# Weight remainders from GpSimd to VectorE in a two-block fp32 kernel, with V products added up in PSUM

## The chip, the cores and the metric

The kernel runs on one core of a Trainium2 chip, as one program. The metric is the device time of one execution in microseconds.

## The reference

Two network blocks run one behind the other on a sequence of 512 tokens of width 1024, all in float32. The first has two layers (gated linear attention, latent attention, each with a SwiGLU). The second ends in `peer`, and only that part is touched here:

```
q = (hc @ w_query).reshape(PEER_CHUNK, PEER_HEADS, PEER_KEY_DIM)
s1, s2 = products of the halves of q with keys_1 and keys_2       # 128 keys each
v1, i1 = lax.top_k(s1, 16);  v2, i2 = lax.top_k(s2, 16)
cand = v1[..., :, None] + v2[..., None, :]                        # 16 x 16
top_s, pos = lax.top_k(cand, 16)                                  # 8 heads
experts = take_along_axis(i1 * 128 + i2, pos);  gate = softmax(top_s)
act = gelu(einsum('chkd,cd->chk', expert_u[experts], hc))
out = einsum('chk,chkd->cd', gate * act, expert_v[experts])
```

There are 16384 experts of width 1024, eight heads, and sixteen experts a head and token. In the end `x = x + gate2 * peer(h2)` and a last norm.

## The kernel before

**Two ways through the experts.** For 448 of the 512 tokens (`ND`) the kernel computes every expert densely: `act = gelu(U h)` for 128 blocks of 128 experts, then a gate matrix that is zero for experts not chosen, then `V` as another 128 blocks. For the first 64 tokens (`GT`) it gathers the rows of the chosen experts: 64 gathers of 128 rows from `u_rows` (a dot product each on VectorE, `dve_dot`) and 64 from `v_rows` (`dve_row`, a weighted addition).

**Blocks, splits and the ring.** Every weight block is 128 x 1024 in float32. It is loaded to `raw`, ScalarE makes `w_hi` (rounded to fp32r, `act_hi`, line 668), and the remainder `w_lo = raw - w_hi` is formed by GpSimd in four pieces of 256 columns (`split`, line 613). TensorE then does 24 matmuls (three for each 128 columns, line 2010). `RING` is 4: `raw`, `w_hi` and `w_lo` have four slots. `act_hi` of block m waits until TensorE has finished block m-4 (`blk_done`), TensorE waits for `lo_done`, and SP loads block m when the remainder of block m-4 is there.

**The U stage.** Blocks 0 to 51 run in a loop. Beside them VectorE routes (`dve_router`): a loop over four token tiles with 21 steps each, in which `dve_top16` finds maxima and indices of 16 lists of 128 and then 8 lists of 256, and one-hot products pick the indices. A step waits for its own end (`own_d.link`). Then ScalarE takes the exponential (line 1160, after its work for block 51), VectorE finishes the softmax and `t_ix`, and TensorE transposes. Blocks 56 to 111 run beside the one-hots: for each block VectorE makes four one-hot products of eight tokens (lines 1902 to 1906) and TensorE sixteen short matmuls, which build the gate matrix; ScalarE copies it to `w_st`, and it goes to DRAM. ScalarE writes each block's `g_act` to DRAM as well. Blocks 112 to 127 come last. In the last eight of these VectorE and ScalarE make the first group of gated activations (`gated(0, k)`). ScalarE's order for k is: split of block 123+k, `wa_hi` of k, `g_act` of block 120+k.

**The V stage.** It has `NG` = 16 groups of eight blocks. The group's operand is `wa_hi`, `wa_lo` (two buffers): `gated(g, k)` multiplies `e_g` (activations) by `e_w` (gates, one buffer of 1.79 MB, loaded group by group once the last product of the group before has read it) to `e_t`, ScalarE rounds it to `wa_hi`, VectorE forms `wa_lo`. While TensorE works on block k of group g, VectorE makes `gated(g+1, k)`, and then `add(g, k)` adds the finished bank times a gate to `x`. ScalarE's order for index n = 8g+k is: split of block n+3, then `wa_hi`.

```
for g in range(NG - 1):
    for k in range(GE):
        gated(g + 1, k, (g + 1) % 2)
        add(g, k)
```

GpSimd's program holds all remainders from block 5 of the kernel on, and its gathers stand between them. The sum of the gathered V rows lies in `pa` (four PSUM banks), is moved to `t_sum`, and eight matmuls with `t_sel` fold its halves.

Of the kernel before, what the change touches and what calls it, by code (L numbers as in the profile page):

```python
# [32 lines left out]
P = 128  # L33
# [39 lines left out]
U_FIRST, U_GATES = 56, 56  # L73
U_LAST = NK - U_FIRST - U_GATES
# [17 lines left out]
    ("query", 16), ("expert_u", 128), ("expert_v", 128),  # L92
# [65 lines left out]
def two_blocks(nc, A, out):  # L158
# [167 lines left out]
    t_sum = ar("t_sum", 80 * K, [D])  # L326
# [4 lines left out]
    t_sel = at("t_sel", rstd_off + 1536, [GT])  # L331
# [5 lines left out]
    act_dram = nc.dram_tensor("expert_act", [NK, P, ND], F32, kind="Internal").ap()  # L337

# [254 lines left out]
    V_FROM, V_DOTS = 26, 32  # L593
# [9 lines left out]
    def rows_by(v):  # L603

        return min(ROWS, max(0, v - V_DOTS) * 3 // 4)

    def pool_program(pool):
# [12 lines left out]
        gates = M0["expert_u"] + U_FIRST  # L620
# [3 lines left out]
        u_rows, v_rows = A["u_rows"], A["v_rows"]  # L624
        issued = {"u": 0, "v": 0}

        def gather_u():
            j = issued["u"]
            issued["u"] += 1
            if j >= U_SLOTS:  # L630
                pool.wait_ge(row_used, j - U_SLOTS + 1)
            nc.gpsimd.indirect_dma_start(out=t_row[j % U_SLOTS][:, :], out_offset=None, in_=u_rows,
                                         in_offset=bass.IndirectOffsetOnAxis(ap=t_ix[:, j:j + 1], axis=0))\
              .then_inc(u_in[j % U_SLOTS], 16)

        def gather_v():
            j = issued["v"]
            issued["v"] += 1
            if j >= V_SLOTS:
                pool.wait_ge(row_used, ROWS + j - V_SLOTS + 1)  # L640
            nc.gpsimd.indirect_dma_start(out=t_out[j % V_SLOTS][:, :], out_offset=None, in_=v_rows,
                                         in_offset=bass.IndirectOffsetOnAxis(ap=t_ix[:, j:j + 1], axis=0))\
              .then_inc(v_in[j % V_SLOTS], 16)

        for m in range(gates // RING * RING, last):
            split(m, m % RING)
            b = m - gates
            if b == 1:
                pool.wait_ge(row_ready, 2)
                pool.wait_ge(rt_mm, 1)  # L650
                for _ in range(U_SLOTS):
                    gather_u()
            late = 1 if b < U_GATES else 4
            if b >= 2 and issued["u"] < min(ROWS, U_SLOTS + dots_by(b - late)):
                gather_u()
            v = m - M0["expert_v"]
            if v >= V_FROM and issued["v"] < min(ROWS, V_SLOTS + rows_by(v - 5)):
                gather_v()
# [686 lines left out]
    def dve_add(bank, gate, k, norm, first=0):  # L1345

        TA = slice(first, S // 2)
# [6 lines left out]
        nc.vector.scalar_tensor_tensor(out=x[:, k, first:], in0=bank[:, first:], scalar=gate, in1=x[:, k, first:],  # L1354
# [480 lines left out]
    def dve_router(dve):  # L1835
        v = nc.vector

        def step(ins):
            own_d.link(dve, ins)

# [47 lines left out]
        v.tensor_tensor(t_sel[:, :], ident[:, 0:GT], ident[:, GT:2 * GT], ALU.add)  # L1888
# [7 lines left out]
        for n in range(ND // OHT):  # L1896
# [728 lines left out]
```

## Time and profile before

| | |
|---|---|
| median of 3 runs | 2981.24 us (2977.86 to 2984.52) |
| the profiled execution | 2986.69 us, its span 2984.9 us |
| TensorE matmuls busy | 2862.8 us, 96% |
| VectorE busy | 1869.4 us, 63% |
| ScalarE busy | 1116.4 us, 37% |
| GpSimd busy | 1941.8 us, 65% |
| remainders on GpSimd (line 613) | 2016 pieces, 923 ns each, 1796 us |
| mean granted TensorE clock | 0.986 |

Matmuls are pipelined and their ends are modelled: a busy TensorE isn't at its peak, and their starts tell more than their lengths. Line 2010 is a helper through which all matmuls go, so tiles tell them apart: `ps<-h_hi,w_hi` and its kin are U blocks, `ps<-wa_hi,w_hi` V blocks, `pa<-oh_gate,oh_key` one-hots. Times in a row are microseconds from the start of the span, then the length.

### The profile page before, as it was taken

The numbers are of one execution on the slowest core, as the hardware profiler recorded it, in microseconds if no ns is written. First come the engines' busy times: TensorE is split into PE (matmuls) and PEld (weight loads), VectorE is DVE, ScalarE is ACT, GpSimd is POOL, SyncE is SP. The second block draws the span as 40 slices with busy tenths as digits, with TensorE's granted clock in tenths as the row PEclk, the third lists the DMA queues.
The fourth block names the chain that finished last, engine by engine and source line by source line (L and its number), as shares of the span: only waits on it lengthen the run. The fifth ranks groups of instructions, "written<-read, shape, count | busy, mean of one in ns | idle before, by whom it ended". The sixth has DMA issues, their size and how long they took to land.

```text
span 2984.9 us, 43150 instructions
## 1 busy us (share of the span) xinstructions
PE 2862.8 (96%) x14606; PEld 2448.7 (82%) x14606; DVE 1869.4 (63%) x2910; ACT 1116.4 (37%) x1499; POOL 1941.8 (65%) x2148
## 2 busy tenths in 40 slices
PE   7899999999999999999999999999998999998888
PEld 5677888777788878787789999889998888888887
DVE  7957555234445541797408995999935666766763
ACT  5554222246442223334324334655643222322322
POOL 2635776654167765786456777768867887776763
PEclk9999999999999999999999999999999999999999
DMA  8315555522145553232233445878775777677671
GB/s 333 120 37 214 196 192 165 164 85 84 36 135 193 192 183 105 86 102 78 77 107 115 159 153 165 286 262 288 280 281 193 268 263 243 240 269 244 231 253 64
DMA packets 184385, 532.76 MB, mean 178 GB/s; under 512 B 17377, under 2 KB 79585, under 8 KB 182497
## 3 DMA queue, kind: packets, MB, share of 16 engines
q1 hardware_dynamic: 143584, 402.44, 40.5%
q0 software_dynamic: 18432, 67.12, 6.6%
q10 hardware_dynamic: 22272, 61.98, 5.3%
q8 instruction: 53, 0.87, 0.1%
q14 instruction: 44, 0.35, 0.0%
HBM read 470.65 MB, written 60.82 MB: 178 GB/s over the span
## 4 chain that ended last, share of the span: by engine, by line
PE 39%; POOL 22%; issue 21%; DVE 11%; DMA 4%; ACT 2%; SPq 0%; POOLq 0%; ACTq 0%; DVEq 0%
PE ps L2010 36%; POOL w_lo L613 22%; DMA e_g<-expert_act 3%; PE pa L2010 3%; DVE oh_gate L1906 2%; DVE e_t L1946 2%; DVE pa L1925 1%; DVE wa_lo L1949 1%; ACT wa_hi L1207 1%; DVE t_row L1915 1%; DVE oh_key L1903 1%; DVE oh_hit L1902 0%; DVE ada L1279 0%; DVE x L1354 0%; DMA cols<-in_cols 0%
## 5 line engine op out<-in xcount | busy, mean ns | idle before, releaser
L613 POOL TENSOR_TENSOR w_lo<-raw,w_hi 128x256 fp32r<-128x256 f32 x2016 | 1796.2, 923 | 961.8 <-ACT w_hi L668 958.1
L2010 PE MATMUL ps<-h_hi,w_hi 128*128 128x512 f32 (+1 forms) x2392 | 917.5, 384 | 13.5 <-ACT h_hi L763 4.0
L2010 PE MATMUL ps<-h_hi,w_lo 128*128 128x512 f32 (+1 forms) x2392 | 908.4, 380 | 0.0
L2010 PE MATMUL ps<-h_lo,w_hi 128*128 128x512 f32 (+1 forms) x2392 | 886.4, 379 | 0.0
L668 ACT ACTIVATE w_hi<-raw 128x1024 fp32r<-128x1024 f32 x509 | 538.5, 1059 | 685.0 <-PE ps L2010 527.1
L2010 PEld LDWEIGHTS ps<-h_hi,w_hi 128*128 128x128 f32 x2392 | 450.5, 188 | 90.2 <-issue 8.8
L2010 PEld LDWEIGHTS ps<-h_hi,w_lo 128*128 128x128 f32 x2392 | 450.3, 188 | 68.6 <-issue 0.2
L2010 PEld LDWEIGHTS ps<-h_lo,w_hi 128*128 128x128 f32 x2392 | 450.0, 188 | 68.4 <-issue 0.7
L2010 PE MATMUL ps<-wa_hi,w_hi 128*128 128x448 f32 x1024 | 384.0, 375 | 54.0 <-DVE wa_lo L1949 52.3
L2010 PE MATMUL ps<-wa_lo,w_hi 128*128 128x448 f32 x1024 | 381.8, 373 | 0.0
L2010 PE MATMUL ps<-wa_hi,w_lo 128*128 128x448 f32 x1024 | 381.1, 372 | 0.0
L2010 PEld LDWEIGHTS ps<-wa_hi,w_hi 128*128 128x128 f32 x1024 | 197.2, 193 | 76.2 <-issue 47.8
L1354 DVE SCALAR_TENSOR_TENSOR x<-ps,mod,x 128x448 f32<-128x448 f32 (+1 forms) x162 | 112.0, 693 | 227.3 <-PE ps L2010 227.2
L1949 DVE TENSOR_TENSOR wa_lo<-e_t,wa_hi 128x448 fp32r<-128x448 f32 x128 | 178.3, 1393 | 113.6 <-ACT wa_hi L1207 112.3
L1279 DVE CUSTOM_DVE_ANT_0 ada<-ada,cvec 128x1024 f32<-128x1024 f32 x144 | 225.2, 1594 | 31.2 <-DMA ada<-in_ada 26.8
L1207 ACT ACTIVATE wa_hi<-e_t 128x448 fp32r<-128x448 f32 x128 | 74.0, 578 | 387.1 <-DVE e_t L1946 384.8
L2010 PEld LDWEIGHTS ps<-wa_hi,w_lo 128*128 128x128 f32 x1024 | 197.0, 192 | 17.7
L2010 PEld LDWEIGHTS ps<-wa_lo,w_hi 128*128 128x128 f32 x1024 | 197.1, 193 | 17.4
L1946 DVE TENSOR_TENSOR e_t<-e_g,e_w 128x448 f32<-128x448 f32 x128 | 106.0, 828 | 118.2 <-DMA e_g<-expert_act 117.5
L1124 ACT ACTIVATE g_act<-ps 128x448 f32<-128x448 f32 x128 | 69.9, 546 | 257.7 <-PE ps L2010 256.1
L1613 DVE TENSOR_TENSOR f_pr<-f_sg,ps 128x512 f32<-128x512 f32 x44 | 30.3, 688 | 214.2 <-PE ps L2010 207.0
L1906 DVE TENSOR_TENSOR oh_gate<-oh_hit,r_gate 128x1024 f16<-128x1024 f16 x112 | 155.9, 1430 | 0.0
(376 smaller groups left out, 3312.5 us busy)
## 6 DMA issues: line engine op xcount, KB each, us to landing
ada<-in_ada SPq DMA_DIRECT2D x144, 512.0 KB, 8.8
raw<-in_expert_u SPq DMA_DIRECT2D x128, 512.0 KB
raw<-in_expert_v SPq DMA_DIRECT2D x128, 512.0 KB
raw<-in_ffn_in SPq DMA_DIRECT2D x88, 512.0 KB
expert_act<-g_act ACTq DMA_DIRECT2D x128, 224.0 KB
gate_matrix<-w_st ACTq DMA_DIRECT2D x14, 2048.0 KB
e_w<-gate_matrix SPq DMA_DIRECT2D x16, 1792.0 KB
e_g<-expert_act SPq DMA_DIRECT2D x128, 224.0 KB
```

Of the source, the lines that this page charges most:

```text
L613: last = nc.gpsimd.tensor_tensor(w_lo[:, k, c:c + 256], raw[:, k, c:c + 256], w_hi[:, k, c:c + 256].bitcast(F32), ALU.subtract)
L668: nc.scalar.activation(w_hi[:, k, :], raw[:, k, :], ACT.Copy).then_inc(hi_done, 1)
L1124: nc.scalar.activation(g_act[:, k % 2, :], ps[:, (T + k) % RING, GT:], ACT.Gelu_apprx_tanh)\
L1207: nc.scalar.activation(wa_hi[:, b, k, :], e_t[:, :], ACT.Copy).then_inc(wa_h, 1)
L1279: return nc.vector.tensor_tensor_reduce(out=w, in0=w, in1=cvec[:, :], scale=1.0, scalar=0.0, op0=ALU.mult, op1=ALU.add, accum_out=dst).the ...
L1354: nc.vector.scalar_tensor_tensor(out=x[:, k, first:], in0=bank[:, first:], scalar=gate, in1=x[:, k, first:], op0=ALU.mult, op1=ALU.add).th ...
L1613: nc.vector.tensor_tensor(f_pr[:, :], f_sg[:, q, :], ps[:, (T + 2 * q + 1) % RING, :], ALU.mult)\
L1903: v.tensor_tensor(oh_key[:, b, :, :, :], column, key2, ALU.is_equal)
L1906: ins = v.tensor_tensor(oh_gate[:, b, a, :, :, :], oh_hit[:, b, :, :, :], parts[a], ALU.mult)
L1946: v.tensor_tensor(e_t[:, :].rearrange("p (t k) -> p t k", k=WTOK), e_g[:, k % 4, :].rearrange("p (t k) -> p t k", k=WTOK), e_w[:, :, k, :] ...
L1949: v.tensor_tensor(wa_lo[:, b, k, :], e_t[:, :], wa_hi[:, b, k, :].bitcast(F32), ALU.subtract).then_inc(wa_done, 1)
L2010: return nc.tensor.matmul(out, a, b, start=start, stop=stop_)
```

## The change

GpSimd's program ends its remainders with U block 3 (`U_BEGUN` = 4); behind them it has only the gathers. VectorE forms all others, 1024 columns in one instruction, at places written into its own order: 48 of them in the routing, whose loop over token tiles is unrolled (one after every 1.75 steps, twelve a tile), blocks 52 to 55 behind it, one in each one-hot group, one ahead of each step of the last sixteen U blocks, and in the V stage one in each `gated`, between the product and `wa_lo`, for the block two ahead. The V products are no longer added to `x` block by block: the eight output tiles add up in eight PSUM banks over all sixteen groups, and `x` gets them once at the end. The gathered V rows add up in SBUF, and their sum goes by a matmul into the first 64 columns of the same banks. ScalarE's program and SP's are as before.

```
-        gates = M0["expert_u"] + U_FIRST
+        gates = M0["expert_u"] + U_BEGUN
         with pool.Fori(2, gates // RING) as i:
...
-        for m in range(gates // RING * RING, last):
-            split(m, m % RING)
...
+        pool.wait_ge(blk_done, M0["expert_v"])
+        for j in range(ROWS):
...
         def step(ins):
             own_d.link(dve, ins)
+            n = steps["done"] = steps["done"] + 1
+            for b in range((n - 1) * U_ROUTED // 84, n * U_ROUTED // 84 if n <= 84 else 0):
+                dve_remainder(dve, M0["expert_u"] + U_BEGUN + b)
...
-        with dve.Fori(0, TT) as i:
-            own_d.begin(i, 21)
+        for i in range(TT):
...
         v.memset(r_z[:, :, :, :], 0.0).then_inc(top_done, 1)
+        for b in range(U_BEGUN + U_ROUTED, U_FIRST - 2):
+            dve_remainder(dve, M0["expert_u"] + b)
...
+            if n:
+                dve_remainder(dve, M0["expert_u"] + U_FIRST + n - 1)
             for j in range(dots_by(n), dots_by(n + 1)):
                 dve_dot(dve, j)
...
+    def dve_remainder(dve, m):
+        if m < M0["end"]:
+            if m == M0["expert_u"] + U_BEGUN:
+                dve.wait_ge(lo_done, m)
+            dve.wait_ge(hi_done, m + 1)
+            nc.vector.tensor_tensor(w_lo[:, m % RING, :], raw[:, m % RING, :], w_hi[:, m % RING, :].bitcast(F32), ALU.subtract)\
+              .then_inc(lo_done, 1)
...
                             e_w[:, :, k, :], ALU.mult).then_inc(wa_t, 1)
-            dve.wait_ge(wa_h, val(GE * g + k + 1, 2 * GE))
+            if n is not None:
+                dve_remainder(dve, n)
+            dve.wait_ge(wa_h, GE * g + k + 1)
             v.tensor_tensor(wa_lo[:, b, k, :], e_t[:, :], wa_hi[:, b, k, :].bitcast(F32), ALU.subtract).then_inc(wa_done, 1)
...
+        gates = M0["expert_u"] + U_FIRST
+        for b in range(U_GATES, U_BLOCKS):
+            dve_remainder(dve, gates + b - 1)
+            if b == U_BLOCKS - GE:
+                dve.wait_ge(wb_mm, OH_FREE + ND // 4)
+                v.tensor_tensor(t_sel[:, :], ident[:, 0:GT], ident[:, GT:2 * GT], ALU.add)
+            if b >= U_BLOCKS - GE:
+                gated(0, b - (U_BLOCKS - GE), 0, None)
             for j in range(dots_by(b), dots_by(b + 1)):
                 dve_dot(dve, j)
-        dve.wait_ge(tile_free, T)
+        for n in (-1, 0, 1):
+            dve_remainder(dve, m + n)
         for g in range(NG - 1):
             for k in range(GE):
-                gated(g + 1, k, (g + 1) % 2)
-                add(g, k)
                 n = GE * g + k
+                gated(g + 1, k, (g + 1) % 2, m + n + 2)
...
+        v.tensor_tensor(t_sum[0][:, :], t_sum[0][:, :], t_sum[1][:, :], ALU.add).then_inc(row_ready, 1)
+        for k in range(GE):
+            dve_remainder(dve, m + GE * (NG - 1) + k + 2)
         for k in range(GE):
             dve_squares(dve, 7, k - 1)
-            add(NG - 1, k, None, 7)
+            add(k)
...
-                out = pe_bank(pe, T + n, i, 2 * GE)
+                out = v_bank[k][:, GT:]
                 for e in range(GE):
-                    last = unit(out[:, GT:], (m + n) % RING, e * P, wa_hi[:, g % 2, e, :], wa_lo[:, g % 2, e, :], e == 0, e == GE - 1)
-                last.then_inc(blk_done, 1)
+                    first, last = g == 0 and i is None, g == NG - 1
+                    done = unit(out, (m + n) % RING, e * P, wa_hi[:, g % 2, e, :], wa_lo[:, g % 2, e, :],
+                                first and e == 0, last and e == GE - 1)
+                if last:
+                    pe.wait_ge(row_ready, 3)
+                    done = mm(v_bank[k][:, 0:GT], t_sum[0][:, k * P:(k + 1) * P], t_sel[:, :], True, True)
+                done.then_inc(blk_done, 1)
```

## Rows read from the trace of the kernel before

**Rows 1.** The page's part 4: the chain that ended last, by line

```profile
PE ps L2010 36%; POOL w_lo L613 22%; DMA e_g<-expert_act 3%; PE pa L2010 3%; DVE oh_gate L1906 2%; DVE e_t L1946 2%; DVE pa L1925 1%; DVE wa_lo L1949 1%; ACT wa_hi L1207 1%; DVE t_row L1915 1%; DVE oh_key L1903 1%; DVE oh_hit L1902 0%; DVE ada L1279 0%; DVE x L1354 0%; DMA cols<-in_cols 0%
```

**Rows 2.** Stretches: length; busy (count) of PE, PEld, DVE, ACT, POOL; clock; DMA

```profile
1581.00:1810.00 229.00, 229.00 (x1132) 212.26 (x1131) 223.24 (x869) 76.52 (x95) 173.02 (x187) 1.00 0.47 150
1853.80:2188.10 334.30, 329.75 (x2241) 298.90 (x2240) 323.39 (x301) 197.42 (x223) 255.73 (x270) 0.99 0.80 276
...
2265.80:2314.70 48.90, 39.88 (x193) 35.71 (x191) 28.81 (x34) 13.84 (x18) 32.84 (x35) 0.97 0.62 211
2314.70:2973.70 659.00, 610.85 (x2897) 557.27 (x2898) 422.77 (x454) 186.59 (x237) 473.87 (x548) 0.96 0.67 232
2625.00:2695.00 70.00, 70.00 (x340) 63.60 (x339) 46.05 (x50) 21.38 (x27) 53.05 (x62) 1.00 0.68 240
2715.00:2785.00 70.00, 70.00 (x347) 64.85 (x347) 46.18 (x50) 21.02 (x27) 54.51 (x63) 1.00 0.68 239
```

**Rows 3.** The chain in order of time: start, length, what, count

```profile
1579.19 252.94 PE ps L2010 x1248
...
2018.34 4.91 PE ps L2010 x24
...
2024.19 4.91 PE ps L2010 x24
```

**Rows 4.** VectorE in order of time, V stage: start, length, line, [idle before]

```profile
2523.32 1.10 DVE L1946 TENSOR_TENSOR e_t<-e_g,e_w 128x448 f32<-128x448 f32 x1
...
2536.47 0.63 DVE L1946 TENSOR_TENSOR e_t<-e_g,e_w 128x448 f32<-128x448 f32 x1 [8.51 <-DMA e_g<-expert_act]
...
2878.38 5.40 DVE L1949 TENSOR_TENSOR wa_lo<-e_t,wa_hi 128x448 fp32r<-128x448 f32 x1 [0.64 <-ACT wa_hi L1207]
```

**Rows 5.** GpSimd in order of time beside the last row of rows 4

```profile
2877.81 5.49 POOL L613 TENSOR_TENSOR w_lo<-raw,w_hi 128x256 fp32r<-128x256 f32 x8
```

**Rows 6.** TensorE in order of time after a stop in the V stage

```profile
2400.49 0.74 PE L2010 MATMUL ps<-wa_hi,w_hi 128*128 128x448 f32 x1 [3.62 <-DVE wa_lo L1949]
...
2401.39 0.57 PE L2010 MATMUL ps<-wa_hi,w_lo 128*128 128x448 f32 x1
...
2401.77 0.57 PE L2010 MATMUL ps<-wa_hi,w_hi 128*128 128x448 f32 x1
```

**Rows 7.** One line's instructions, five early remainders: min/median/max ns

```profile
L1393 DVE TENSOR_TENSOR w_lo<-raw,w_hi x5: 1221/1226/1226, 20.9 to 54.4; 128x1024 fp32r<-128x1024 f32 x5
```

**Rows 8.** VectorE in order of time, routing: start, step 11's end, end

```profile
1581.07 1.76 DVE L1853 COPY r_w<-r_s 128x2048 f32 x1
...
1617.63 0.16 DVE L1844 COPY r_wait<-consts 128x1 f32<-128x1 f32 x1
...
1810.13 0.11 DVE L1872 MEMSET r_z<- 128x64 f32 x1 [0.25 <-DVE r_i L1869]
...
1836.40 0.69 DVE L1877 TENSOR_REDUCE r_z<-r_i 128x32 f32<-128x512 f32 x1 [26.16 <-ACT r_i L1160]
```

**Rows 9.** Groups of VectorE from 1581 to 1812: count | busy, mean ns

```profile
L1867 DVE TENSOR_TENSOR r_oh<-r_oh,r_ixf 128x2048 f32<-128x2048 f32 x8 | 21.7, 2711 | 0.3
L1866 DVE TENSOR_TENSOR r_oh<-r_kf,consts 128x2048 f32<-128x2048 f32 x8 | 19.6, 2450 | 0.3
```

**Rows 10.** One tile's instructions, one-hot products: min/median/max ns

```profile
L1906 DVE TENSOR_TENSOR oh_gate<-oh_hit,r_gate x112: 676/1220/6442, 1849.5 to 2178.9; 128x1024 f16<-128x1024 f16 x112
```

**Rows 11.** ScalarE in order of time in the last eight U blocks

```profile
2231.95 0.55 ACT L1124 ACTIVATE g_act<-ps 128x448 f32<-128x448 f32 x1 [1.96 <-PE ps L2010]
...
2232.98 1.06 ACT L668 ACTIVATE w_hi<-raw 128x1024 fp32r<-128x1024 f32 x1 [0.48 <-ACT g_act L1124]
...
2233.95 0.56 ACT L1207 ACTIVATE wa_hi<-e_t 128x448 fp32r<-128x448 f32 x1
```

**Rows 12.** VectorE in order of time, last U blocks and first of V

```profile
2234.54 0.80 DVE L1949 TENSOR_TENSOR wa_lo<-e_t,wa_hi 128x448 fp32r<-128x448 f32 x1 [2.64 <-ACT wa_hi L1207]
...
2281.13 0.63 DVE L1946 TENSOR_TENSOR e_t<-e_g,e_w 128x448 f32<-128x448 f32 x1 [14.94 <-DMA e_g<-expert_act]
```

More of the change, by code:

```diff
@@ L325, in two_blocks @@
     t_out = [at(f"t_out{i}", h_off + 4 * K * i, [D]) for i in range(V_SLOTS)]
-    t_sum = ar("t_sum", 80 * K, [D])
+    t_sum = [at(f"t_sum{i}", h_off + 4 * K * (V_SLOTS + i), [D]) for i in range(2)]
     t_ix = at("t_ix", rstd_off + 512, [ROWS], U32)
@@ L337, in two_blocks @@
     act_dram = nc.dram_tensor("expert_act", [NK, P, ND], F32, kind="Internal").ap()
+    v_bank = [pa[:, k, :] for k in range(4)] + [ps[:, k, :] for k in range(4)]
     def col(name, i, rows=P):
@@ L623, in pool_program @@
                 split(i * RING + k, k)
[L624 to L629, printed above, removed]
+        for m in range(gates // RING * RING, gates):
+            split(m, m % RING)
+        pool.wait_ge(row_ready, 2)
+        pool.wait_ge(rt_mm, 1)
+        for j in range(ROWS):
             if j >= U_SLOTS:
                 pool.wait_ge(row_used, j - U_SLOTS + 1)
[L632 removed]
+            nc.gpsimd.indirect_dma_start(out=t_row[j % U_SLOTS][:, :], out_offset=None, in_=A["u_rows"],
                                          in_offset=bass.IndirectOffsetOnAxis(ap=t_ix[:, j:j + 1], axis=0))\
               .then_inc(u_in[j % U_SLOTS], 16)
[L636 to L638 removed]
+        pool.wait_ge(blk_done, M0["expert_v"])
+        for j in range(ROWS):
             if j >= V_SLOTS:
                 pool.wait_ge(row_used, ROWS + j - V_SLOTS + 1)
[L641 removed]
+            nc.gpsimd.indirect_dma_start(out=t_out[j % V_SLOTS][:, :], out_offset=None, in_=A["v_rows"],
                                          in_offset=bass.IndirectOffsetOnAxis(ap=t_ix[:, j:j + 1], axis=0))\
               .then_inc(v_in[j % V_SLOTS], 16)
[L645 to L658 removed]
     own_a, own_d = Own(act_own), Own(dve_own)
@@ L1343, in dve_scaled, with dve_add @@
             dve_lo(dve, n, k)
-    def dve_add(bank, gate, k, norm, first=0):
-        TA = slice(first, S // 2)
+    def dve_add(bank, gate, k, norm):
         if k == DT - 1 and norm in HALVED:
@@ L1353, in dve_add @@
             return
-        nc.vector.scalar_tensor_tensor(out=x[:, k, first:], in0=bank[:, first:], scalar=gate, in1=x[:, k, first:],
+        nc.vector.scalar_tensor_tensor(out=x[:, k, :], in0=bank, scalar=gate, in1=x[:, k, :],
                                        op0=ALU.mult, op1=ALU.add).then_inc(tile_free, 1)
@@ L1887, in dve_router @@
         v.tensor_copy(t_ix[:, :], t_dot[:, :]).then_inc(row_ready, 1)
-        v.tensor_tensor(t_sel[:, :], ident[:, 0:GT], ident[:, GT:2 * GT], ALU.add)
+        for b in range(U_FIRST - 2, U_FIRST):
+            dve_remainder(dve, M0["expert_u"] + b)
         v.tensor_copy(iota_t[:, :, :], bc(iota, 2, 2))
@@ L1931, in dve_peer, with gated @@
         m, T = M0["expert_v"], T0["expert_v"]
[L1932 to L1934 removed]
+        def gated(g, k, b, n, i=None):
             def val(n, per):
[L1937 removed]
+                return n
             if k == 0:
@@ L2479, in pe_peer @@
         group(NG - 2)
-        pe.wait_ge(row_ready, 3)
-        for k in range(DT):
-            last = mm(pa[:, 0, k * GT:(k + 1) * GT], t_sum[:, k * P:(k + 1) * P], t_sel[:, :], True, True)
-        last.then_inc(row_mm, 1)
         group(NG - 1)
```

59 lines of the change are left out of this document (23 added, 36 removed).

## The prediction

> **What bounds the kernel now.** I read the page first. The chain that ended last is TensorE's, but 22% of it is GpSimd's weight remainders [rows 1], so I cut the part that changes into stretches and asked in each whose wait ends last.
>
> In the routing stretch TensorE runs without a gap: U blocks 0 to 51 are 1248 matmuls in 252.94 us, 4.86 us a block [rows 3], while VectorE is busy 223 of 229 us [rows 2]. VectorE has no room there, and nobody waits for it. Once it is done it sits idle for 26 us until ScalarE's exponential [rows 8]. That idle time is all the slack it has.
>
> In the one-hot stretch a block and its one-hot matmuls take 5.85 us when TensorE sets the pace [rows 3], so 56 need 327.8 us; the stretch is 334.3 [rows 2]. The 6.5 us are waits for one-hots: VectorE's products take 0.68 us alone, 1.22 in the middle and up to 6.4 beside GpSimd [rows 10].
>
> The V stage is where TensorE waits. Its last fifteen groups take 659 us [rows 2], 43.9 a group. Two undisturbed stretches of 70 us hold 340 and 347 matmuls [rows 2]: the step from matmul to matmul has two values, 2% apart. With the U stage's 4.86 us as the lower, a block costs 4.86 to 4.96, a group 38.9 to 39.7, and 120 blocks 583 to 595 us. The rest is this loop: the last gated product of a group ends at 2524.4, the next load of e_w may start, and the next product starts 12.05 us later [rows 4]; then come eight products, each with a wa_lo, an x addition and often a row. Some are stretched: a wa_lo that takes 0.63 us alone (an e_t of equal size does [rows 4]) takes 5.40 behind eight remainders of GpSimd in a row, 5.49 us [rows 4, 5]. After such a stop TensorE also runs slower: following one of 3.6 us its step is 0.38 us instead of 0.20 [rows 6], the lower clock, for some nine matmuls, about 1.6 us lost.
>
> **The change, part by part.**
>
> *A remainder on VectorE.* Five early blocks are done so already, at 1.226 us each [rows 7]. Back to back, VectorE instructions overlap by some 0.07 us at most, so I take 1.2, with 1.16 and 1.23 as bounds.
>
> *The routing.* Four tiles take 1581.07 to 1810.13, 57.3 us each [rows 8]. Added are 12 x 1.2 = 14.4 us a tile. Given back is what GpSimd took: the eight products of L1867 show 2.71 us where the same shape should need about 2.29 (1.226 plus 1024 more elements at the slope from 448 elements in 0.63 to 1024 in 1.226), and L1866 averages 2.45 [rows 4, 7, 9]. That is 3.4 + 1.3 us, and I allow 4 more for the small casts, sums and loop registers: 8.5 in all, bounds 0 and 12. A tile becomes 57.3 - 2.1 + 14.4 = 69.6 us, and in it TensorE needs only 12 x 4.86 = 58.4. VectorE becomes the bound. The remainders are spread by step count, not by time: the first eleven steps of a tile take 1617.63 - 1581.07 = 36.6 us and get six of them, so TensorE runs dry there, while in the short steps behind it catches less than it lost. The last block that can be late is 45, whose remainder follows step 11 of tile four: 1581.1 + 3 x 69.6 + 36.6 - 0.8 + 6 x 1.2 = 1832.9. Blocks 45 to 51 then run in 7 x 4.86 = 34.0 us, to 1866.9, against 1832.1 before [rows 3]. **+35 us**, bounds +30 (1.16 and 12) and +43 (1.23 and 0). The lower clock after the gaps falls mostly where TensorE would wait anyway. Behind it nothing is added: VectorE ends the routing near 1860, before block 51 does, so the exponential, the softmax and the transposes follow block 51 as before, and the remainders of 52 to 55 fit in VectorE's former 26 us of idle time.
>
> *One-hots.* A group costs VectorE 4 x 0.68 + 1.2 + 0.75 x 1.2 (three dots in four groups, priced at the same 1024 elements) = 4.8 us, below 5.85. TensorE sets the pace: of 6.5 us I take back 6, bounds 2 and 6.5.
>
> *The last eight U blocks.* This is the step that I think decides. The loop puts gated(0, k) behind the remainder of block 119+k and ahead of that of block 120+k. gated ends with wa_lo, which waits for ScalarE's wa_hi; ScalarE, whose order is unchanged, makes wa_hi(0, k) after the split of block 123+k, and that waits until TensorE has finished block 119+k (RING is 4). So the remainder of 120+k can't start until block 119+k is over and a whole chain has run behind it. The rows give the chain: from g_act's start at 2231.95 to the split at 2232.98, to wa_hi at 2233.95, to wa_lo at 2234.54 is 2.59 us [rows 11, 12]; then wa_lo 0.63 and the remainder 1.2. That is 4.4; g_act starts about 0.2 after TensorE could have gone on (a record of 0.37 us against a step of 0.20, an estimate). 4.65 us x 8 = 37. Two of the eight also have a dot between, 2.4 us. Before, GpSimd made these remainders beside it and the stretch had no gap. Each stop is longer than the 3.6 us one that was followed by nine slow matmuls [rows 6], so 8 x 1.6 = 13 more. **+53 us**, bounds 40 (full clock throughout) and 66 (twice the slow matmuls). Behind the waiting VectorE stand the remainder, SP's load of the block four later (it waits for lo_done) and TensorE.
>
> The clock in this step is worth a second look. Rows show one slow spell after one stop of 3.6 us [rows 6]. The Trainium skill (TensorE: Matmul & The Clock Gate, section "HAM oscillation — how this bites in real kernels") says that a wait which recurs in every round drops the clock again in every round, so that its price is paid each time and not once. By that the step costs 53 us, as I have it; with one drop for all eight it would cost 41.
>
> *V, first group.* Loads and order around e_w(1) are unchanged: its first product starts 15.3 us after U ends at 2265.8 [rows 12]. The remainder of V block 2 now stands behind that product: 15.3 + 0.6 + 1.2 = 17.1 us, where TensorE wants it after two blocks, 9.7 to 9.9. A stop of 7.2 to 7.4 us, with one or two slow spells (1.6 to 3.3), on eight blocks of 38.9 to 39.7: 47.7 to 50.4 us against 48.9 [rows 2]. **0.**
>
> *V, the rest.* Gone are the x additions with their wait for each block, GpSimd's remainders, the PSUM bank waits, and the stop before the t_sum matmuls. A product's turn is 0.63 + 1.2 + 0.63 + 0.75 x 1.2 = 3.4 us on VectorE, under a block. Through ScalarE's order wa_lo number n still follows block n-1, so the last product of a group ends about 3.5 us into block 6 of the eight (2.3 for split, copy and wa_lo, and a row). Add 12.05 for e_w [rows 4], 0.6 and 1.2: the first remainder of the next group is there 17.4 us after that block's start, and TensorE wants it after four blocks, 19.5 to 19.8. It is hidden with 2 us to spare, and the products behind it have seven blocks in which to catch up. So TensorE runs through: 583 to 595 us, plus the eight t_sum matmuls, about 3. Against 659 that is -61 to -73, **-66 us**. The additions at the end stand after six remainders, but the last of these needs only block 123, and four blocks remain for seven additions.
>
> *Sum.* +35 - 6 + 53 + 0 - 66 = +16 us. The profiled span 2984.9 becomes about 3001 (its own time was 2986.7, 1.8 above the span). The median of the runs shown is 2981.24, 5.4 below the profiled time, and so I say 2981.2 + 16 = **2997 us**. With all bounds together it is -11 to +46.
>
> **The rivals.**
>
> *A, the other side: the chain in the last eight U blocks isn't there,* because wa_hi comes early enough that the remainder is made during the block before. Then +35 - 6 - 66 = -37: 2944 us. For it: gated is short, and the stretch had no gap before. Against it: wa_lo at 2234.54 lies 2.6 us behind the start of g_act, which itself waited for TensorE [rows 11, 12]. It decides if this stretch costs less than 37 us, 4.6 a block. Chance 0.12.
>
> *B: the e_w load becomes the stop again.* At a load of over 14 us (a faster stage asks the same bytes in less time: DMA share 0.67 now [rows 2]) TensorE waits for the third block of each group. At 16 us that is 2 us and perhaps a slow spell, 14 times: 28 to 50 us, 3025 to 3047. Against it: 12.05 with the queues as they are. Chance 0.08.
>
> *C: the routing costs nothing,* if remainders slip into time in which VectorE waits for its own results. Then +16 - 35 = -19: 2962. Against it: busy 223 of 229 us [rows 2]. Chance 0.04.
>
> *D: the terms at their kind bounds* (full clock in the last U blocks, the short matmul step in V, routing +30): 30 - 6 + 40 - 70 = -6 to a few us: no change, 2975 to 2987. Chance 0.13.
>
> **Numbers.** My forecast has 0.63, with its own range 2987 to 3015. What a measurement can tell here is about 0.2%, 6 us: faster (A, C) 0.16, same (D) 0.13, slower (the forecast, B) 0.71. The range that leaves out A and B's far end is 2965 to 3020.
>
> **What would show it.** Routing: VectorE from first to last step 275 to 285 us, TensorE gaps of 2 to 4 us in the first half of each tile, block 51 ending 30 to 43 us later. Last U blocks: eight gaps of 4.5 to 5 us, each ended by a VectorE w_lo, the stretch of sixteen blocks near 130 us instead of 78, granted clock well under 1. V: one gap of 7 us before block 2, then none; no wa_lo over 0.7 us. I am wrong if the last U blocks show no gaps, if V shows a gap a group, or if the routing grows by other than about 12 us a tile.

## The result and the profile after

The changed kernel takes 3001.93 us (median of 7 executions, 2989.27 to 3004.5) against 2982.14 before (7, 2977.86 to 2990.07). The ratio is 1.0051, with a 95% interval of 1.0029 to 1.0074: slower by half a per cent. The forecast was 2997. The profiled execution is one of the faster ones, 2989.83 us, its span 2988.0.

ScalarE's `g_act` of a U block starts as soon as TensorE has finished the block, so it marks the stages. After, in order of time, U blocks 0, 51, 111 and 127:

```profile
1579.49 0.55 ACT L1109 ACTIVATE g_act<-ps 128x448 f32<-128x448 f32 x1 [2.01 <-PE ps L2008]
...
1857.93 0.54 ACT L1109 ACTIVATE g_act<-ps 128x448 f32<-128x448 f32 x1 [2.57 <-PE ps L2008]
...
2206.09 0.55 ACT L1109 ACTIVATE g_act<-ps 128x448 f32<-128x448 f32 x1 [1.67 <-PE ps L2008]
...
2343.18 0.54 ACT L1109 ACTIVATE g_act<-ps 128x448 f32<-128x448 f32 x1 [10.92 <-PE ps L2008]
```

Before, the same four marks stand at 1584.09, 1832.16, 2187.18 and 2266.00. With the last V matmul as a fifth mark, this table holds the whole comparison, and one row for each run that follows (all from profiled executions; V runs from the fourth mark to the last V matmul):

| us | to mark 1 | blocks 0 to 51 | 51 to 111 | 111 to 127 | V | span |
|---|---|---|---|---|---|---|
| before | 1584.1 | 248.1 | 355.0 | 78.8 | 707.5 | 2984.9 |
| after | 1579.5 | 278.4 | 348.2 | 137.1 | 633.2 | 2988.0 |
| e1_again | 1581.5 | 278.4 | 348.9 | 136.4 | 633.5 | 2990.3 |
| e2_u_order | 1584.0 | 278.4 | 348.1 | 83.1 | 633.7 | 2938.9 |
| e3_pool_routing | 1580.9 | 248.1 | 348.2 | 137.1 | 644.5 | 2970.4 |
| e4_both | 1581.3 | 248.1 | 348.8 | 83.4 | 643.9 | 2917.2 |
| e5_v_ahead | 1579.6 | 248.1 | 348.9 | 83.4 | 656.3 | 2928.0 |
| e6_v_alone | 1582.6 | 248.1 | 353.0 | 78.8 | 643.9 | 2918.0 |
| e7_banks_only | 1581.0 | 248.1 | 356.6 | 78.8 | 676.4 | 2952.5 |
| e8_fill | 1580.9 | 278.4 | 348.2 | 122.3 | 644.3 | 2985.8 |
| e9_u_ahead | 1582.1 | 248.1 | 348.1 | 80.3 | 635.3 | 2905.4 |
| e10_three_ahead | 1579.0 | 248.1 | 348.9 | 80.1 | 624.7 | 2892.4 |

After against before: +30.3, -6.8, +58.3, -74.3 us. The part ahead of the first mark, which the change doesn't touch, lies anywhere from 1579.0 to 1584.1 in these profiles, so its -4.6 is no gain. The other four add up to +7.5.

The stretches of after, with the columns of [rows 2] (length; busy and count of PE, PEld, DVE, ACT, POOL; clock; DMA share, GB/s):

```profile
1581.00:1821.00 240.00, 220.45 (x1046) 200.02 (x1045) 237.35 (x862) 69.62 (x87) 0.00 (x0) 0.97 0.40 134
1821.00:1858.00 37.00, 35.28 (x175) 32.18 (x174) 29.78 (x43) 11.32 (x15) 0.00 (x0) 1.00 0.50 171
1858.00:2193.00 335.00, 335.00 (x2255) 304.48 (x2253) 258.05 (x379) 202.35 (x230) 43.87 (x45) 1.00 0.81 277
2213.00:2343.00 130.00, 91.35 (x356) 80.43 (x355) 29.20 (x37) 26.99 (x37) 4.29 (x3) 0.83 0.36 128
2343.00:2392.00 49.00, 42.50 (x197) 38.84 (x196) 24.19 (x34) 13.48 (x18) 5.25 (x5) 0.90 0.71 238
2390.00:2976.50 586.50, 586.50 (x2902) 543.57 (x2901) 364.47 (x447) 186.82 (x238) 95.89 (x75) 1.00 0.74 258
```

In the routing VectorE is busy 237.35 of 240 us and TensorE 220.45, which had no gap before. In the last U blocks TensorE works 91 of 130 us at a granted clock of 0.83, and no engine is busy for more than that: something waits in a circle. The last fifteen V groups run without a single gap.

The circle, in the order of the chain: ScalarE's three rows, VectorE's two, TensorE's next matmul with the idle time ahead of it in brackets (from three views in order of time, of ScalarE, VectorE and TensorE).

```profile
2258.33 0.54 ACT L1109 ACTIVATE g_act<-ps 128x448 f32<-128x448 f32 x1 [9.45 <-PE ps L2008]
...
2259.36 1.06 ACT L653 ACTIVATE w_hi<-raw 128x1024 fp32r<-128x1024 f32 x1 [0.48 <-ACT g_act L1109]
2260.32 0.56 ACT L1192 ACTIVATE wa_hi<-e_t 128x448 fp32r<-128x448 f32 x1
```

```profile
2260.91 0.63 DVE L1952 TENSOR_TENSOR wa_lo<-e_t,wa_hi 128x448 fp32r<-128x448 f32 x1 [9.71 <-ACT wa_hi L1192]
2261.46 1.22 DVE L1909 TENSOR_TENSOR w_lo<-raw,w_hi 128x1024 fp32r<-128x1024 f32 x1
```

```profile
2262.80 0.73 PE L2008 MATMUL ps<-h_hi,w_hi 128*128 128x448 f32 x1 [4.51 <-DVE w_lo L1909]
```

From `g_act` to the next matmul are 4.47 us, link by link what the prediction read in [rows 11, 12]. VectorE had been idle for 9.71 us ahead of it, with the remainder that TensorE wanted standing behind the waiting `wa_lo`.

VectorE in the V stage, by groups (count | busy, mean ns | idle before). No `wa_lo` is stretched any more, 0.62 us in the mean, and VectorE has idle time left ahead of both:

```profile
L1909 DVE TENSOR_TENSOR w_lo<-raw,w_hi 128x1024 fp32r<-128x1024 f32 x118 | 143.8, 1219 | 17.0 <-ACT w_hi L653 17.0
...
L1952 DVE TENSOR_TENSOR wa_lo<-e_t,wa_hi 128x448 fp32r<-128x448 f32 x112 | 69.6, 622 | 86.1 <-ACT wa_hi L1192 85.3 <-issue 0.8
```

### The profile page after: what moved, and what is told of

Read it like the earlier page. It is cut to its first block and busy times, and to the rows that moved or that the text cites. A ratio compares the mean times of both kernels' runs of the same rounds, so it can differ in the third digit from the quotient of the medians.

```text
span 2988.0 us, 41860 instructions
## 1 busy us (share of the span) xinstructions
PE 2867.2 (96%) x14606; PEld 2454.1 (82%) x14606; DVE 1791.7 (60%) x3032; ACT 1115.3 (37%) x1499; POOL 1075.8 (36%) x1140
## 5 line engine op out<-in xcount | busy, mean ns | idle before, releaser
L616 POOL TENSOR_TENSOR w_lo<-raw,w_hi 128x256 fp32r<-128x256 f32 x1008 | 926.3, 951 | 653.5 <-ACT w_hi L653 652.4
L1909 DVE TENSOR_TENSOR w_lo<-raw,w_hi 128x1024 fp32r<-128x1024 f32 x252 | 307.1, 1220 | 54.1 <-ACT w_hi L653 50.9
L641 POOL DMA_INDIRECT t_out<-in_v_rows,t_ix x64 | 84.4, 1319 | 334.0 <-DVE t_sum L1927 287.0
L2008 PE MATMUL pa<-wa_hi,w_hi 128*128 128x448 f32 x512 | 188.5, 368 | 6.5 <-DVE w_lo L1909 6.5
L2008 PE MATMUL pa<-wa_lo,w_hi 128*128 128x448 f32 x512 | 188.0, 367 | 0.0
L2008 PE MATMUL pa<-wa_hi,w_lo 128*128 128x448 f32 x512 | 188.0, 367 | 0.0
L2008 PE MATMUL ps<-wa_hi,w_hi 128*128 128x448 f32 x512 | 187.3, 366 | 0.0
L2008 PE MATMUL ps<-wa_hi,w_lo 128*128 128x448 f32 x512 | 187.0, 365 | 0.0
L2008 PE MATMUL ps<-wa_lo,w_hi 128*128 128x448 f32 x512 | 186.9, 365 | 0.0
L1952 DVE TENSOR_TENSOR wa_lo<-e_t,wa_hi 128x448 fp32r<-128x448 f32 x128 | 79.6, 622 | 166.0 <-ACT wa_hi L1192 165.3
L1597 DVE TENSOR_TENSOR f_pr<-f_sg,ps 128x512 f32<-128x512 f32 x44 | 30.3, 689 | 214.2 <-PE ps L2008 207.0
```

Source lines behind the costliest of these rows:

```text
L616: last = nc.gpsimd.tensor_tensor(w_lo[:, k, c:c + 256], raw[:, k, c:c + 256], w_hi[:, k, c:c + 256].bitcast(F32), ALU.subtract)
L1597: nc.vector.tensor_tensor(f_pr[:, :], f_sg[:, q, :], ps[:, (T + 2 * q + 1) % RING, :], ALU.mult)\
L1909: nc.vector.tensor_tensor(w_lo[:, m % RING, :], raw[:, m % RING, :], w_hi[:, m % RING, :].bitcast(F32), ALU.subtract)\
L1952: v.tensor_tensor(wa_lo[:, b, k, :], e_t[:, :], wa_hi[:, b, k, :].bitcast(F32), ALU.subtract).then_inc(wa_done, 1)
L2008: return nc.tensor.matmul(out, a, b, start=start, stop=stop_)
```

## The experiments

Diffs are against the changed kernel. The comparison is with the kernel before, whose own median over all later runs lay between 2981.7 and 2982.6.

**The changed kernel again, and its U order mended.**

> The changed kernel once more. Its seven runs so far fall into two groups, 2989 to 2991 and 3002 to 3005 us, 12 us apart. Theory: TensorE's step from matmul to matmul in the V stage keeps one of two values (0.2027 or 0.2067 us) from its last stop on, and the last stop stands ahead of 120 blocks: 120 x 24 x 0.004 = 11.5 us. Then the runs fall again into groups near 2990 and 3002, and a profile of about 3000 shows 0.2067 from V block 2 to the end. Rival: the chip or a stretch ahead of the changed part makes the two groups, and a slow profile shows V at 0.2027 as well.

Measured: 2992.44 us (9 executions), ratio 1.0049 (1.0030 to 1.0069). The ratio holds, the two groups less clearly: seven executions lie from 2988.6 to 2995.6, two at 3000.4 and 3001.6. The profiled one took 2992.11 and ran at the short step throughout V, so this run doesn't show what a slower execution does; the last section takes that up.

In `e2_u_order` the remainder moves ahead of the wait:

```
         for b in range(U_GATES, U_BLOCKS):
-            dve_remainder(dve, gates + b - 1)
+            if b <= U_BLOCKS - GE:
+                dve_remainder(dve, gates + b - 1)
...
-                gated(0, b - (U_BLOCKS - GE), 0, None)
+                gated(0, b - (U_BLOCKS - GE), 0, gates + b)
...
-        for n in (-1, 0, 1):
+        for n in (0, 1):
```

> In the last eight U blocks the remainder of block 120+k stands between the product and wa_lo of gated(0, k), not behind it; nothing else is changed. Theory (the order makes the chain): the eight stops of 4.9 to 6.0 us are gone and with them the slow clock behind them; U block 111 to 127 takes 79 us instead of 137, and the kernel 58 less than after: 2932 to 2944. Rival (loads make the stops: e_g for k of 4 and more is asked for only after a raw load): stops of 4 us remain for four of the eight blocks, and at most 30 us are gained, 2972.

Measured: 2945.12 us (6), ratio 0.9887 (0.9861 to 0.9913). The same instructions in another order are worth 47 to 57 us by the medians (against 2992.44 and 3001.93) and 54.0 in the stage itself (137.1 to 83.1). TensorE's clock in this stretch (columns as above):

```profile
2213.00:2298.00 85.00, 80.99 (x395) 73.46 (x394) 31.05 (x38) 29.95 (x41) 3.55 (x3) 1.00 0.63 216
```

So the chain, and nothing in the number of VectorE's instructions, made 54.0 of the +58.3.

**The routing's remainders back on GpSimd, and both repairs together.** The edit is one line:

```
-U_BEGUN, U_ROUTED = 4, 48
+U_BEGUN, U_ROUTED = 52, 0
```

> GpSimd forms the remainders up to U block 51, VectorE from 52 on; the routing has none. Theory (VectorE is the bound of the routing once it holds twelve remainders a tile): block 0 to 51 takes 248 us again instead of 278, 30 less than after: 2960 to 2972. Rival (the routing's loss is only a shift, the idle time behind it takes it up): under 10 us gained.

Measured: 2959.04 us (11), ratio 0.9932 (0.9914 to 0.9950). Blocks 0 to 51 take 248.1 us again, to the tenth as before. TensorE, VectorE and GpSimd in the routing:

```profile
1581.00:1812.00 231.00, 231.00 (x1142) 214.19 (x1141) 225.07 (x862) 76.94 (x96) 174.01 (x189) 1.00 0.49 153
```

The loop is unrolled here too, so unrolling costs and gives nothing; the remainders on VectorE are the whole +30.

> e2 and e3 together. If the two costs add up: 88 us less than after, 2902 to 2914, 0.975 of the kernel before. If one only hides the other (a later or earlier U stage meets another load or wait): 20 or more less than the sum, 2925 or above.

Measured: 2907.99 us (5), ratio 0.9760 (0.9736 to 0.9784). The two costs add up: 30.3 and 53.7 us in their stages, and 84 to 94 by the medians.

**What the V stage gains, and from which edit.** `e6_v_alone` leaves all U remainders on GpSimd. `e7_banks_only` leaves all V remainders there too, and of the change has only the eight banks and the sums of rows in SBUF. One line of its diff; the others give GpSimd its remainders back, with the gathers between them:

```
...
-                gated(g + 1, k, (g + 1) % 2, m + n + 2)
+                gated(g + 1, k, (g + 1) % 2, None)
...
```

> The V part of the change alone: the U stage's remainders are all formed by GpSimd, with its gathers between them, as before; in the V stage VectorE forms them and the products add up in eight banks. Theory: the parts of the sum are independent, so this gives the V term alone: U blocks 0 to 51 in 248 us, the last sixteen in 79, V in 633 to 644. That is 74 us (shorter step) to 63 us (longer step) under the kernel before, 2908 to 2920. Rival: GpSimd's remainders right up to V delay VectorE (its reads and writes stretch beside GpSimd's), so that the one-hot stretch takes 355 us and not 348 and V's first group starts later; then 7 us more, 2915 to 2927.

Measured: 2918.01 us (4), ratio 0.9796 (0.9767 to 0.9826): V's part alone is worth 64 us by the medians. The one-hot stretch keeps a stop of 3.3 us for a one-hot product beside GpSimd, 353.0 us against 348.8 in `e4_both`; the rival named there is right about the place, if not the size.

> All remainders are formed by GpSimd, in U and in V, as before; only the V products' way is changed: eight banks over sixteen groups, x added once at the end, gathered rows in SBUF. It divides the V gain of 74 us between the two edits. Theory (stretching beside GpSimd is the main cost): a wa_lo or e_t still waits behind up to eight remainders of GpSimd in a row, but VectorE has one instruction a block less, 1.2 us, and TensorE doesn't wait for banks. VectorE's turn for a group falls by about 8 us of 44, so the V stage gives back half or more: 650 to 680 us, total 2925 to 2955. Rival (the additions were the whole loss): V in 633 to 645 as in the changed kernel, total 2908 to 2920. Rival (the additions lay beside other work): V near 700, total 2975 or more.

Measured: 2954.31 us (5), ratio 0.9903 (0.9866 to 0.9941): 28 us by the medians. The other 36 come with the remainders. In V itself the banks bring 31.1 us (707.5 to 676.4, inside the theory's 650 to 680) and the remainders 32.5 (676.4 to 643.9). But `e6_v_alone` ran at the long matmul step behind its one stop, 11.5 us in all, and `e7_banks_only` only for some 570 matmuls, 2.3 us (last section); at equal step I estimate the remainders at some 42. Remainders on VectorE with the old banks were not run, so the split holds for this order of the two edits. VectorE of `e7_banks_only`, in order of time, and GpSimd beside it:

```profile
2798.85 5.75 DVE L1962 TENSOR_TENSOR wa_lo<-e_t,wa_hi 128x448 fp32r<-128x448 f32 x1 [0.65 <-ACT wa_hi L1210]
...
2815.65 5.63 DVE L1962 TENSOR_TENSOR wa_lo<-e_t,wa_hi 128x448 fp32r<-128x448 f32 x1 [0.64 <-ACT wa_hi L1210]
```

```profile
2798.51 5.60 POOL L616 TENSOR_TENSOR w_lo<-raw,w_hi 128x256 fp32r<-128x256 f32 x8
...
2815.31 5.48 POOL L616 TENSOR_TENSOR w_lo<-raw,w_hi 128x256 fp32r<-128x256 f32 x8
```

Each `wa_lo`, 0.62 us long by itself, ends 0.49 us after GpSimd's eighth piece. TensorE then waits for it (first row; second row the few other waits), six times and up to 8.7 us, at the start of a group:

```profile
PE pa L2013 <- DVE wa_lo L1962: 34.5, 6, 8.7
PE ps L2013 <- POOL w_lo L616: 3.3, 1, 3.3
```

**The price of the clock.** The changed kernel, with four filler matmuls ahead of the wait in each of the last eight U blocks. VectorE's and ScalarE's orders are untouched; TensorE's loop ends eight blocks earlier, and these blocks are written out behind it, with one wait for the filler's bank. From the diff:

```
         def first(m, T, k, i, per, fill=0):
+            for _ in range(fill):
+                mm(pa[:, 3, :], ones, consts[:, 0:S], True, True)
...
```

> The changed kernel, with four filler matmuls (ones by constants, to a bank that nothing reads) ahead of TensorE's wait for the remainder in each of the last eight U blocks; the chain of waits in them stands as it is. In the changed kernel the sixteen blocks take 137 us where before took 79: eight stops of 4.9 to 6.0 us, 42 together, and 18 more that I put down to matmuls at the lower clock (0.83 in this stretch). Theory: TensorE isn't idle long enough to have its clock lowered, and the 18 us go: 119 to 121 us, granted clock 0.95 or more, total 16 to 18 us under the changed kernel. Rival 1: the 18 us are something else in the chain (each block's chain is stretched, and the stops are only its visible part): then the stretch stays at 135 or more, whatever the clock. Rival 2: four fillers of about 0.5 us each are too short beside a stop of 5 us, and the clock falls later in each stop: part of the 18 goes, 125 to 132 us.

Measured: 2986.17 us (10), ratio 1.0003 (0.9985 to 1.0022). The stage takes 122.3 us and not 137.1, at a granted clock of 0.97:

```profile
2213.00:2335.00 122.00, 111.42 (x453) 86.86 (x452) 30.24 (x38) 28.08 (x39) 4.30 (x3) 0.97 0.42 146
```

14.8 us go with work that computes nothing, so they were the clock's; 43.5 of the 58.3 us over the kernel before stay. That is close to the 40.0 us of the chain's stops and the 3.3 us that two slow spells cost which remained: after the two stops that also hold a dot, where TensorE was idle for 2.13 us behind the fillers, nine matmuls each still ran at the lower clock, and after the six others (0.99 to 1.35 us idle) none. The total fell by 6 us against `e1_again` and 16 against the first median, where 16 to 18 were expected; the profiled execution, 2987.56, ran at the long step in V (644.3 against 633.2), which hides the gain in its own time.

**Better orders.** `e5_v_ahead` forms the remainder of block n+3 ahead of the product:

```
...
-                gated(g + 1, k, (g + 1) % 2, m + n + 2)
+                dve_remainder(dve, m + n + 3)
+                gated(g + 1, k, (g + 1) % 2, None)
...
```

> As e4_both, and in the V stage VectorE forms the remainder of block n+3, ahead of gated(g+1, k), where it was that of block n+2 between product and wa_lo; those of V blocks 0, 1 and 2 stand before the loop. In the changed kernel TensorE stops once in the V stage, 6.9 us ahead of V block 2, because that block's remainder stands behind the first product, which waits for e_w. Theory: with the remainder of block 2 made before the wait the stop goes. 6.9 us and about 2 us of matmuls at the lower clock are won: V stage 643.9 us less 9 in a profile with the longer matmul step (0.2067), 633.7 less 9 with the shorter (0.2027). If a stop is what decides between the two steps, all executions should now show one step, and the times lie within 0.2% of each other, near 2897 us with the shorter step. Rival 1: the load of raw is late next (the slot of block n+3 is free only once block n-1 is over), and the remainder now holds up wa_lo; then V shows new waits ended by VectorE, 2 us a group, and the time is 2908 or more. Rival 2: the step is set by something else than a stop; then the times still fall in two groups 11 us apart.

Measured: 2929.24 us (5), ratio 0.9831 (0.9806 to 0.9857), 21 us over `e4_both`. The stop ahead of V block 2 went and eleven others came, ended by `wa_lo`:

```profile
PE pa L2010 <- DVE wa_lo L1952: 17.8, 11, 4.6
PE ps L2010 <- DVE w_lo L1909: 2.1, 2, 1.8
```

The theory failed, and rival 1's signs came: new waits for VectorE, and a time above 2908; what the remainder waits for in the rows below is ScalarE's split, though, and not a load. Four rows of VectorE show the turn:

```profile
2424.81 1.23 DVE L1909 TENSOR_TENSOR w_lo<-raw,w_hi 128x1024 fp32r<-128x1024 f32 x1 [0.33 <-ACT w_hi L653]
2425.95 0.62 DVE L1947 TENSOR_TENSOR e_t<-e_g,e_w 128x448 f32<-128x448 f32 x1
2427.21 0.63 DVE L1952 TENSOR_TENSOR wa_lo<-e_t,wa_hi 128x448 fp32r<-128x448 f32 x1 [0.65 <-ACT wa_hi L1192]
2428.16 1.23 DVE L1909 TENSOR_TENSOR w_lo<-raw,w_hi 128x1024 fp32r<-128x1024 f32 x1 [0.32 <-ACT w_hi L653]
```

Remainder, product, ScalarE's copy and `wa_lo` now follow each other, 3.35 us a turn even with no row or dot in it, and the remainder itself waits 0.3 us for ScalarE. Between product and `wa_lo` the remainder had lain beside the copy: in the changed kernel two products start at 2357.56 and 2359.96, 2.40 us apart. A group's eight turns can't begin before its `e_w` is there, and 7.6 us more for eight of them is more than the 2 us that the prediction found to spare; that this is why the stops came is argued, not tested by itself.

`e10_three_ahead` uses that: it forms V remainders 0 to 3 before the first wait for `e_w`, and then block n+3's in the old place. In it and in `e9_u_ahead`, which has V as in `e4_both`, the remainder of 120+k in the last U blocks stands ahead of `gated(0, k)`. The line of V:

```
...
-                gated(g + 1, k, (g + 1) % 2, m + n + 2)
+                gated(g + 1, k, (g + 1) % 2, m + n + 3 if n else None)
...
```

> As e4_both, but in the last eight U blocks the remainder of block 120+k stands ahead of gated(0, k) instead of between its product and wa_lo. e4_both keeps one stop of 2.3 us there, and the sixteen blocks take 83.4 us against 78.8 before: behind the fourth product VectorE has a dot, and the fifth product waits for a load of e_g until 2239.23 while the remainder of block 124 stands behind it. Theory: the remainder needs only ScalarE's split of three turns earlier, so ahead of the product it is never late: 79 us, no stop, 4 to 5 us under e4_both. Rival: the remainder has to wait for its slot (TensorE four blocks back) and pushes product and wa_lo back in each turn; then the sixteen blocks take 84 us or more.

> As e9_u_ahead, and in the V stage VectorE forms the remainders of blocks 0 to 3 before the first product that waits for e_w, and from the second product on that of block n+3 between product and wa_lo. e5_v_ahead had the remainder of n+3 ahead of the product: there a group's last wa_lo came after a split, a remainder, a product and a copy in a row, and TensorE stopped eleven times for wa_lo. Theory: between product and wa_lo the remainder lies beside ScalarE's copy and costs no turn, and block 4's remainder is there about 17.5 us into V, where TensorE wants it at 19.5: no stop in V at all, 6.2 us of stop and 3 us of slow matmuls less than e4_both, together with the U part 13 us: about 2895 us with the shorter matmul step, 2906 with the longer. Rival 1: the remainder of n+3 has to wait for ScalarE's split, which needs block n-1 done, and wa_lo is late as in e5_v_ahead: 2915 or more. Rival 2: without any stop ahead of V the step is always one of the two, so all times lie within 0.2% of each other.

Measured: 2910.17 us (4), ratio 0.9754 (0.9724 to 0.9785), and 2895.74 us (5), ratio 0.9717 (0.9690 to 0.9743). The first takes 80.3 us for the sixteen blocks where `e4_both` took 83.4, and has no stop over 1.5 us there; by the median nothing can be told. The second is the fastest kernel of the study, 2.8% under the kernel before. From the last U block on it has this (columns as above):

```profile
2252.00:2870.00 618.00, 617.20 (x3050) 571.90 (x3050) 387.84 (x480) 198.23 (x253) 95.10 (x80) 1.00 0.75 264
```

TensorE is without a matmul for 0.8 of 618 us, in one short wait for a remainder at the start of V (2256.84).

## Why the prediction was right

**The sum.** Forecast +35 - 6 + 53 + 0 - 66 = +16. The profile shows +30.3 - 6.8 + 58.3 - 74.3 = +7.5, with the short matmul step in all of V (last section); with the long one V gives back 11.5 less, and the sum is +19. The medians of the two comparisons differ by +19.8 and +9.9, one on each side of the forecast. Each part has the sign, the place and the mechanism forecast for it, and its experiment. How near the total came is partly luck: the parts are off by -4.7, -0.8, +5.3 and -8.3 us, which cancel in part, and each median depends on how many executions fell in the slower group.

**Routing, +35 forecast, +30.3 measured.** VectorE became the bound, and undoing this part alone brings back 248.1 us. The size is off because a tile takes 67.9 us and not 69.6. A remainder adds less than its length: in a row of the changed kernel one starts at 1581.73 and the next instruction at 1582.87, so it costs 1.14 us, below my bound of 1.16. 48 of them are 54.7 us, and the routing on VectorE grew from 229.1 to 272.3 (I had said 275 to 285), so 11.5 us came back, near my upper bound of 12, where I took 8.5. The products show it beside [rows 9], six of the eight of each form in this view; all eight give the same means:

```profile
L1854 DVE TENSOR_TENSOR r_oh<-r_kf,consts 128x2048 f32<-128x2048 f32 x6 | 13.7, 2290 | 0.1
L1855 DVE TENSOR_TENSOR r_oh<-r_oh,r_ixf 128x2048 f32<-128x2048 f32 x6 | 13.7, 2288 | 0.1
```

2.29 us was the figure worked out for them, and with GpSimd's remainders back (`e3_pool_routing`) they take 2.55 and 2.71 again. The gaps were forecast at 2 to 4 us in the first half of each tile. They are 1.7 and 3.6 to 3.7 us there in tiles two to four and 1.7 more behind the middle (0.3 in tile two); tile one has only the last, 1.5.

**One-hots, -6 forecast, -6.8 measured.** The products that took 0.68 to 6.44 us [rows 10] now all take the same, while the two kernels that leave these remainders to GpSimd keep most of the loss, 353.0 and 356.6 us for this stretch:

```profile
L1896 DVE TENSOR_TENSOR oh_gate<-oh_hit,r_gate x112: 677/685/690, 1874.8 to 2185.5; 128x1024 f16<-128x1024 f16 x112
```

**The last eight U blocks, +53 forecast, +58.3 measured.** The trace shows eight stops: from matmul to matmul 4.9 us (5.2 once), and 6.0 where a dot stands between; less a step of 0.20 each they cost 40.0 us together, and were sized at 39.6. `e2_u_order` shows the cause, since it only moves the remainder ahead of the wait. The term that was short is the clock's, 13 against 18.3: after a stop not always nine but 8 to 16 matmuls run at the lower clock. TensorE in order of time, one such spell's first and last, and the step behind it:

```profile
2250.81 0.74 PE L2008 MATMUL ps<-h_hi,w_hi 128*128 128x448 f32 x1 [4.86 <-DVE w_lo L1909]
2251.34 0.57 PE L2008 MATMUL ps<-h_lo,w_hi 128*128 128x448 f32 x1
...
2255.45 0.57 PE L2008 MATMUL ps<-h_hi,w_hi 128*128 128x448 f32 x1
2255.82 0.41 PE L2008 MATMUL ps<-h_lo,w_hi 128*128 128x448 f32 x1
2256.07 0.37 PE L2008 MATMUL ps<-h_hi,w_lo 128*128 128x448 f32 x1
```

Their step is 0.37 us, the 1.2 GHz level, and 0.20 to 0.21 behind it. Such a spell came after every one of the eight stops and cost 1.5 to 2.9 us, 2.3 in the mean, where I took 1.6. The Trainium skill (TensorE: Matmul & The Clock Gate, section "HAM oscillation — how this bites in real kernels") says that a wait that recurs drops the clock anew each time; the trace agrees, eight spells for eight stops. `e8_fill` took 14.8 of the 18.3 us away by keeping TensorE at work.

**V, -66 forecast, -74.3 measured.** One stop ahead of block 2, forecast at 7.2 to 7.4 us: 6.7 here and 7.3 in `e1_again`, counted like those above. The first group took 48.3 us (2342.98 to 2391.30), forecast at 47.7 to 50.4, against 48.9 before. Then come fifteen groups without a gap, 585.3 us with the eight t_sum matmuls, forecast at 586 to 598. The load of `e_w` (rival B) stayed hidden at a DMA share of 0.74. The difference of 8 is mostly one of size: I put V's rest at the middle of the two matmul steps, and this execution ran at the short one throughout. With the long step V takes 644 to 645, -63.

**The rivals.** A and C each gave the time without one term, and the kernels with that term undone measure it: 2944 for A, 2945.12 in `e2_u_order`; 2962 for C, 2959.04 in `e3_pool_routing`. That is the strongest sign that the terms were not right by luck alone. That 2945.12 comes within 1.1 us of A's figure is chance, though: three executions lie from 2937.3 to 2940.7 and three from 2949.6 to 2950.4, none near the median.

**What came otherwise.** Three of the signs that I named missed by a little: VectorE's routing took 272.3 us and not 275 to 285, the sixteen U blocks 137.1 and not near 130, and two of their eight gaps were 5.6 us and not 4.5 to 5.

## What to carry to other kernels

When an instruction that feeds the bound engine is put into another engine's order, look at what stands ahead of it: behind an instruction that waits for the bound engine itself it closes a circle, and here eight such circles cost 58 us where VectorE was idle for three quarters of the time. Put it ahead of the wait, or between producer and consumer of a value that another engine is copying, where it cost nothing here. Ahead of the producer it lengthens the turn: in V, where the turns of a group are hurried, that cost 21 us (`e5_v_ahead`); in the last U blocks it did no harm (`e9_u_ahead`, 80.3 against 83.4 us). And weigh work against the busy share of the stretch it goes into: remainders moved to VectorE cost 30 us beside the routing and brought some 36 in the V stage.

## What the runs showed of the hardware

**Two matmul steps at one granted clock.** With TensorE never idle and the granted clock at 1.00, 70 us hold either 347 or 340 matmuls of 448 columns: a step of 0.2027 or 0.2067 us. The first row is of the changed kernel, the second of `e4_both`, in the same stretch of V:

```profile
2625.00:2695.00 70.00, 70.00 (x347) 64.87 (x346) 45.99 (x55) 23.62 (x30) 16.23 (x10) 1.00 0.84 293
```

```profile
2625.00:2695.00 70.00, 70.00 (x341) 63.57 (x340) 44.48 (x53) 21.86 (x28) 14.42 (x10) 1.00 0.85 298
```

In stretches without a stop the step nearly always stays as it is, and it can change at a tiny one. TensorE of `e4_both`, around a wait of 0.29 us, the first and last of 13 steps ahead of it and of 16 behind it:

```profile
2230.72 0.37 PE L2009 MATMUL ps<-h_lo,w_hi 128*128 128x448 f32 x1
...
2233.41 0.37 PE L2009 MATMUL ps<-h_hi,w_lo 128*128 128x448 f32 x1
2234.07 0.46 PE L2009 MATMUL ps<-h_hi,w_hi 128*128 128x448 f32 x1 [0.29 <-DVE w_lo L1909]
...
2234.57 0.37 PE L2009 MATMUL ps<-h_hi,w_lo 128*128 128x448 f32 x1
...
2237.81 0.36 PE L2009 MATMUL ps<-h_hi,w_hi 128*128 128x448 f32 x1
```

That is 2.69 us for 13, 0.2069 each, and 3.24 us for 16, 0.2025 each. It can also change without a stop that the trace shows: in the same trace 25 steps from 2251.78 take 0.2024 us each and 20 from 2257.05 take 0.2065, with no wait between. But in all nine traces whose V stage has no stop behind block 2 the step stays to the end, and 120 blocks of 24 matmuls at 0.004 us are 11.5 us. That fits how executions of such kernels fall in two groups: the changed kernel at 2989.3, 2989.8 and 2990.5, and at 3001.9, 3002.5, 3003.4 and 3004.5. `e10_three_ahead` has four of five from 2894.3 to 2899.9 and one at 2907.3: a kernel whose only stop in V is one of 0.8 us at its start still spreads by 13 us, and the rival that had all times within 0.2% of each other failed.

The traces of different kernels bear the reading out. The three whose V ran at the long step are of executions in their kernel's slower group: `e3_pool_routing` 2972.24 (fastest 2956.71), `e4_both` 2918.96 (2906.02), `e8_fill` 2987.56 (2973.29). Those at the short step are in the faster: the changed kernel 2989.83 and, as `e1_again`, 2992.11, `e2_u_order` 2940.68 (2937.30), `e9_u_ahead` 2907.23 (2903.99), `e10_three_ahead` 2894.25, its fastest. `e6_v_alone`, at the long step with 2919.75, shows no clear groups in four executions. The changed kernel has two traces and every other kernel one, and no kernel has one of either kind. So that the groups are the two steps is argued from the sizes and from this pattern and not shown within a kernel, and what chooses the step stays open.

**An engine can wait behind a run of the other's instructions.** A `wa_lo` that needs 0.62 us took 5.75 while GpSimd ran eight pieces back to back, and ended 0.49 us after the last of them, not between two. From 2300 us on in V, `e7_banks_only` has some nineteen products and `wa_lo` of over 2 us, and all end 0.48 to 0.50 us after such a run of four or more pieces. It isn't the rule, though: some hundred others took about 1.14 us beside GpSimd, and most of these ended while a run was still going on. Of the same trace, a run of GpSimd and a `wa_lo` that ended 0.58 us before the run did:

```profile
2809.59 3.80 POOL L616 TENSOR_TENSOR w_lo<-raw,w_hi 128x256 fp32r<-128x256 f32 x4
```

```profile
2811.67 1.14 DVE L1962 TENSOR_TENSOR wa_lo<-e_t,wa_hi 128x448 fp32r<-128x448 f32 x1 [0.65 <-ACT wa_hi L1210]
```

What decides between the two stays open.
